# The output projection's layer norm: scaling and turning of one tile moved behind the statistics of later tiles

### What is the reference?

```python
merged = sum_b sigmoid(gate_b) * y_b                     # three branches
x1 = LN(ALPHA * x + merged @ w_out) * ln1_g + ln1_b      # the part that changes
f  = (silu(x1 @ w_ffn_gate) * (x1 @ w_ffn_up)) @ w_ffn_down
y  = LN(ALPHA * x1 + f) * ln2_g + ln2_b
```

### Which lines change?

ScalarE's copies of tile i-1 now stand behind the scaling of tile i, VectorE's gain of tile i-1 behind the variance of tile i, and the rows of tile i-3 (not i-2) are turned. Tiles 6 and 7 are turned inside the feed-forward, ahead of its second token group; tile 8 ahead of the third, as before. GpSimd's and the DMA queues' programs are as they were.

```diff
 # TensorE
                 x.then_inc(*o_pe("o", i, n))
-                if n == 3 and i >= 2:
-                    turn_x1(i - 2)
-            turn_x1(7)
+                if n == 3 and i >= 3:
+                    turn_x1(i - 3)
             for g in range(NG):
                 for x, (c, gi) in enumerate(f_chunks(g)):
                     o, n = TG[gi]
                     if g == 0 and x in (0, 2, 4):
+                        if gi == 1:
+                            turn_x1(6)
+                            turn_x1(7)
                         if gi == 2:
                             turn_x1(8)
 # ScalarE
-            for i in range(NT):
-                norm(("o", i))
+            def rows_out(i):
                 a.wait_ge(*o_pool["b", "o", i])
                 if i >= 2:
                     a.wait_ge(*o_pe["xt", i - 2, 1])
                 copy(x1b[i % 2], R[i]).then_inc(*o_act("xb", i))
                 a.activation(R[i], R[i], AF.Copy, scale=ALPHA).then_inc(*o_act("rs", i))
-                if i >= 2:
-                    x1_turned(i - 2)
-            x1_turned(7)
+
+            for i in range(NT):
+                norm(("o", i))
+                if i >= 3:
+                    x1_turned(i - 3)
+                if i:
+                    rows_out(i - 1)
+            rows_out(8)
             f_items = [it for g in range(NG) for it in f_chunks(g)]
             for j, (c, gi) in enumerate(f_items):
                 n = TG[gi][1]
+                if j == 2:
+                    x1_turned(6)
+                    x1_turned(7)
                 if j == 4:
                     x1_turned(8)
 # VectorE; the old norm() did all of this in one go, the gain last
+            def o_gain(i):
+                v.wait_ge(*o_act["id", "o", i])
+                v.wait_ge(*ln_in["o"])
+                v.tensor_tensor(R[i], R[i], LNT[:, 0:2048], ALU.mult).then_inc(*o_dve("g", "o", i))
...
                 if n == 3:
-                    norm(("o", i))
-                    if i >= 2:
-                        x1_turned(i - 2)
-            x1_turned(7)
+                    ls = lst[i]
+                    v.wait_ge(*step_.now())
+                    v.bn_aggr(ls[:, 24:26], ls[:, 0:24]).then_inc(*step_())
+                    v.wait_ge(*step_.now())
+                    v.tensor_scalar(ls[:, 26:27], ls[:, 25:26], EPS, None, ALU.add).then_inc(*o_dve("var", "o", i))
+                    if i >= 3:
+                        x1_turned(i - 3)
+                    if i:
+                        o_gain(i - 1)
+                    v.wait_ge(*o_act["sq", "o", i])
+                    v.reciprocal(ls[:, 28:29], ls[:, 27:28]).then_inc(*step_())
+                    v.wait_ge(*step_.now())
+                    v.scalar_tensor_tensor(ls[:, 29:30], ls[:, 24:25], -1.0, ls[:, 28:29], ALU.mult, ALU.mult).then_inc(*o_dve("nb", "o", i))
+            o_gain(8)
...
                 for x, (c, gi) in enumerate(f_chunks(g)):
                     o, n = TG[gi]
+                    if g == 0 and x == 2:
+                        x1_turned(6)
+                        x1_turned(7)
                     if g == 0 and x == 4:
                         x1_turned(8)
```

More of the change, by code:

```diff
@@ L1067, in dve_program @@
                     v.tensor_tensor(mT[:, m, o:o + n], x0, x1, ALU.add).then_inc(*m_dve("m", m, gi))
[L1070 to L1083, removed]
             def x1_turned(i):
@@ L1095, in dve_program @@
                 v.wait_ge(*o_dve["r", i, n])
-                y = v.bn_stats(lst[i][:, n * 6:(n + 1) * 6], R[i][:, n * 512:(n + 1) * 512])
-                y.then_inc(*step_())
+                v.bn_stats(lst[i][:, n * 6:(n + 1) * 6], R[i][:, n * 512:(n + 1) * 512]).then_inc(*step_())
                 if n == 3:
-                    norm(("o", i))
-                    if i >= 2:
-                        x1_turned(i - 2)
-            x1_turned(7)
+                    ls = lst[i]
[12 more added lines that the diff above has]
+            o_gain(8)
             def f_add(g, n, i):
```

### What did one profiled run look like?

How to read it: one execution, slowest core, us unless ns; L and a number is a source line. 1 busy time by engine, 2 the same in 40 slices (tenths; PEclk the granted TensorE clock), 3 DMA queues, 4 the chain that set the end, 5 groups by cost and what they waited for, 6 DMA issues and landing times.

```text
span 3023.7 us, 44631 instructions; the slowest of 8 cores (2997.2 to 3023.7 us)
## 1 busy us (share of the span) xinstructions
PE 2720.2 (90%) x16268; PEld 1455.8 (48%) x16496; DVE 935.5 (31%) x2157; ACT 506.1 (17%) x1039; POOL 417.0 (14%) x501
## 2 busy tenths in 40 slices
PE   5997899998959749999999987889999999999995
PEld 3654565554434435545555543345445445545542
DVE  2435555555612422222222215411211121121137
ACT  1212222232112421111111103400000000000002
POOL 1002211121410011111111002300000000000005
PEclk9998999999979979999999998899999999999997
DMA  9694544454497453344444372252353153253323
GB/s 155 88 152 120 123 116 120 108 118 112 85 181 130 91 84 56 66 69 70 70 70 70 63 152 75 74 99 52 60 94 66 31 109 64 40 99 67 65 39 125
DMA packets 85233, 274.20 MB, mean 91 GB/s; under 512 B 7712, under 2 KB 26144, under 8 KB 74912
## 3 DMA queue, kind: packets, MB, share of 16 engines
q0 software_dynamic: 69072, 205.64, 40.3%
q1 hardware_dynamic: 15952, 65.71, 6.3%
HBM read 447.05 MB, written 29.88 MB: 158 GB/s over the span
## 4 chain that ended last, share of the span: by engine, by line
PE 75%; DMA 9%; DVE 6%; issue 4%; ACT 2%; POOL 2%; DVEq 0%; another core or an unknown queue 0%; POOLq 0%; ACTq 0%; SPq 0%
PE ps L633 22%; PE ps L592 21%; PE ps L642 11%; PE ps L421 6%; PE ps L368 6%; PE ps L391 2%; DMA arena<-x_own 2%; DMA arena<-w_mem 1%; PE ps L544 1%; DMA arena<-ckT 1%; PE ps L481 1%; DMA arena<-sgu_wT 1%; POOL arena L1200 1%; DMA arena<-state 1%; ACT arena L648 1%
## 5 line engine op out<-in xcount | busy, mean ns | idle before, releaser
L633 PE MATMUL ps<-arena 128*128 128x512 bf16 (+1 forms) x4145 | 687.6, 326 | 12.2 <-DMA arena<-w_gu 6.6
L592 PE MATMUL ps<-arena 128*128 128x512 bf16 (+1 forms) x3792 | 625.5, 325 | 24.4 <-DMA arena<-w_mix 21.3
L633 PEld LDWEIGHTS ps<-arena 128*128 128x128 bf16 x4224 | 355.6, 98 | 344.4 <-issue 14.5
L592 PEld LDWEIGHTS ps<-arena 128*128 128x128 bf16 x3840 | 322.5, 98 | 327.4 <-issue 26.2
L642 PE MATMUL ps<-arena 128*128 128x512 bf16 x1552 | 340.7, 379 | 1.7
L421 PE MATMUL ps<-arena 128*128 128x512 bf16 x1104 | 258.5, 384 | 20.2 <-ACT arena L691 17.5
L1139 DVE TENSOR_TENSOR arena<-arena,ps 128x512 bf16<-128x512 f32 x132 | 73.1, 554 | 619.6 <-PE ps L633 608.4
L642 PEld LDWEIGHTS ps<-arena 128*128 128x128 bf16 x1584 | 154.8, 98 | 185.9
L828 ACT ACTIVATE arena<-ps 128x512 f32<-128x512 f32 x132 | 64.6, 490 | 871.2 <-PE ps L633 871.2
L368 PE MATMUL ps<-arena 128*128 128x384 bf16 x1024 | 177.6, 331 | 33.7 <-DMA arena<-w_ret 33.7
L421 PEld LDWEIGHTS ps<-arena 128*128 128x128 bf16 x1152 | 113.8, 99 | 142.1 <-issue 24.1
(11 more groups left out here) (153 smaller groups left out, 2141.5 us busy)
## 6 DMA issues: line engine op xcount, KB each, us to landing
arena<-w_gu POOLq DMA_DIRECT2D x88, 512.0 KB, 8.2
arena<-w_mix POOLq DMA_DIRECT2D x160, 256.0 KB, 8.5
arena<-w_ret POOLq DMA_DIRECT2D x8, 3072.0 KB, 25.7
arena<-w_fd POOLq DMA_DIRECT2D x16, 1152.0 KB, 10.3
arena<-state SPq DMA_DIRECT2D x16, 1024.0 KB, 5.4
st_s<-arena SPq DMA_DIRECT2D x16, 1024.0 KB, 8.8
arena<-w_ret POOLq DMA_DIRECT2D x8, 1536.0 KB, 15.7
arena<-w_mem POOLq DMA_DIRECT2D x4, 2048.0 KB, 36.8
```

The source lines that it names most:

```text
L592: x = t.matmul(over(p, gi) if src is xT else p[:, 0:n], w[:, k % 8, :], toks(src, k, gi), start=k == 0, stop=k == nk - 1)
L633: x = t.matmul(p[:, 0:n], wgu[(2 * c + q) % 6][:, k, :], mT[:, k, o:o + n], start=k == 0, stop=k == 15)
```

### How fast was the old version?

| | before |
|---|---|
| time, median of 3 runs | 3031.72 us (lowest 3026.24) |
| profiled execution, time | 3025.41 us |
| its span, slowest core | 3023.7 us (other cores 2997.2 to 3021.1) |
| TensorE busy | 2720.2 us, 90% |
| VectorE, ScalarE, GpSimd busy | 31%, 17%, 14% |
| mean granted TensorE clock, cores 0 to 7 | 0.959 to 0.965 |

### Did it help?

The kernel now needs 0.55% less time.

The changed kernel takes 3014.73 us (median of 6 runs; lowest 3011.02) beside 3034.06 us for the kernel before (median of 6, run with it); the ratio is 0.9945 with a 95% interval of 0.9933 to 0.9958. It is faster by about 17 us (0.55%), half of the 34 us that were forecast, and 3014.73 us lies just above the stated range of 2978 to 3014. (Ratios leave out runs in which one die ran at a lower clock than the other; the medians hold them all.)

What follows compares the result with a forecast made beforehand. TensorE was to become the projection's bound at 11.3 us per tile. 45 us won, less 2 for turnings, 7 of idle TensorE and 2 for clock, left 34 off about 3029: 2995 us, range 2978 to 3014.

Steps and rivals of the forecast that it cites:

- a chain through the engines: Output projection before the change: a chain through four engines, not TensorE, spaces ScalarE's square roots 14.72 us apart per tile.
- 8.5 us per tile for the three engines together: Projection after the change: VectorE, ScalarE and GpSimd need 8.5 us per tile, estimated from busy times with short waits.
- the feed-forward starts 45 us earlier: End of projection: eighteen blocks and six turnings take 67.6 us from 1831.84, so feed-forward begins near 1899.5, not 1944.33.
- about 11 us come back at the second token group: Feed-forward's second token group: 2 us for turning tiles 6 and 7, 7 of idle TensorE, 2 for lower clock.
- the 2 us for the clock: Feed-forward's second token group: after TensorE's idle time a lower clock costs perhaps 2 us more.
- The slower case: Projection tiles still move at 14.72 us, plus a 7 us wait and two turnings: about 3039 us; over 2% slower 0.02.

### Why was the prediction wrong by half?

**Main cause.** The change makes VectorE's last small step of each tile's norm (two 128x1 inputs in SBUF) start just behind GpSimd's bias of the tile before, and the step waits until that bias has ended: 4.49 us instead of 0.16. With the step written so that it has one tensor in SBUF and a per-partition scalar, and nothing else altered, it takes 0.21 us, and the stage from the projection's first matmul to the feed-forward's third token group takes 187.6 us, against 202.0 in the changed kernel and 218.8 before. With GpSimd's bias cut into four adds of 512 columns instead, the step, left as it is, takes about 1.1 us (median; at most 1.26), and each add 1.25. So the new order is worth 31 us in this stage and the wait takes back 14.4; 16.8 are left, and the whole kernel gained 16.7.

**That a chain through the engines, with ScalarE waiting 7.29 us for GpSimd's bias, set the pace before, and not TensorE: right.** ScalarE's bf16 copy no longer waits for the bias in the changed kernel, and the time from tile to tile fell from 14.72 us to 12.30.

**"8.5 us per tile for the three engines together", so TensorE becomes the bound at 11.3: this step failed.** The 11.3 us are TensorE's three blocks and one turning; the 8.5 were made up of busy times and short waits. But those busy times came from a trace in whose projection VectorE's steps with two SBUF inputs and GpSimd's bias never ran at the same time. In the new order they do: VectorE's tile takes 12.29 us, 4.33 of them in the stretched step, and VectorE paces the projection. Without the 4.33 it is 7.96, inside the 8.5; and with the one-input step the tiles follow each other every 11.26 us, with TensorE the bound as argued.

**That the feed-forward starts 45 us earlier: too much.** It was 35.0. The forecast meant a start 1899.5 - 1755.4 = 144.1 us after the projection's. The cores' median is 152.6 in the changed kernel and 144.6 with the one-input step: the sum was right for a kernel without the wait.

**That about 11 us come back at the second token group (2 for two turnings, 7 of idle TensorE, 2 for a lower clock): the right kind of cost, too small for the changed kernel.** From the feed-forward's start to its third token group it is 49.4 us instead of 31.2, so 18.2 come back; on the slowest core TensorE is idle for 2.78 and then 10.98 us. With the one-input step 11.8 come back, so most of the excess is the same wait, which makes the last tile's norm late. On one core of that run the idle time was 8.72 us, and the second group's 64 matmuls took 16.53 us at a mean granted clock of 0.84; with ScalarE's two copies of tile 8's rows put behind the first SiLUs as well, they took 13.97 us at 1.00 behind 1.91 us of idling. So the 2 us for the clock were about right, and most of the idle time came from ScalarE's order at this place, not from the turnings. With the copies put behind the SiLUs alone the kernel took 0.9922 of the time before; with both edits 0.9861.

**Taken together.** With the one-input step the forecast's two terms, 45 us won and 11 given back, measured 43.0 and 11.8, and the stage gained 31.2 us beside the 34 forecast. One wait that was put at nothing thus accounts for nearly all of the miss in this stage. The whole kernel's time bounds it less closely: that kernel took 0.9914 of the time before (0.9886 to 0.9943), which is 17 to 35 us less.

**The slower case, tiles still at 14.72 us and a time of about 3039, did not come.** Its idea, that gain and bias go on blocking work across engines, did, in a form that it did not name: not by a semaphore but inside an instruction.

**It could have been read beforehand.** The final norm, which the change doesn't touch, already has the order "gain, bias, next small step". These rows are from the end of the timeline of the kernel before:

```profile
3000.59 4.50 POOL L1316 TENSOR_TENSOR arena<-arena 128x2048 f32<-128x2048 f32 x1 [2.36 <-DVE arena L1128]
...
3004.51 0.60 DVE L1123 SCALAR_TENSOR_TENSOR arena<-arena 128x1 f32<-128x1 f32 x1
3005.03 2.28 DVE L1128 TENSOR_TENSOR arena<-arena 128x2048 f32<-128x2048 f32 x1
...
3007.46 4.49 POOL L1316 TENSOR_TENSOR arena<-arena 128x2048 f32<-128x2048 f32 x1 [2.37 <-DVE arena L1128]
3007.47 6.63 DVE L1128 TENSOR_TENSOR arena<-arena 128x2048 f32<-128x2048 f32 x1 [0.16 <-ACT arena L833]
```

The same gain takes 2.28 us with no bias beside it and 6.63 when it starts 0.01 us behind one: 4.49 + 2.28 is 6.77, nearly the two in a row. The small step there (L1123) lasts 0.60 us instead of 0.16: it starts 0.58 us before the end of a bias (3005.09) and ends with it (3005.11).

The Trainium skill, page "SBUF — State Buffer", section "Who interferes with whom", states that a VectorE instruction with two SBUF inputs contends with a GpSimd instruction that reads SBUF, and that the ports which the two engines share are an exclusive lock. These traces agree: the step takes 4.49 us behind a bias of 4.51, and 1.04 behind a piece of 1.25. The same section of the Trainium skill has VectorE instructions with at most one SBUF input free of it, outside certain fast modes. The traces agree there too: 0.21 us for the one-input step, and 0.69 (0.67 to 0.69 elsewhere) for the residual add, whose second input lies in PSUM, both under a running bias.

### What carries over to other kernels?

Before adding up busy times for a new order, list which instructions will newly run at the same time, and look for a place in the old trace where the same two already do; a duration measured alone need not hold beside another engine's instruction. A VectorE instruction with two SBUF inputs, however small, should not stand right behind the start of a long GpSimd instruction: give it a per-partition scalar in place of the second tensor, or cut the GpSimd work into pieces. When work is moved over the end of a stage, read what each engine's program has ahead of the first thing that the next stage waits for; here two row copies stood ahead of two SiLUs.

### What did the runs show of the hardware?

- The wait between VectorE and GpSimd is not idle time in the profile. It lengthens the waiting instruction (0.16 to 4.49 us), so VectorE looked busy 14.27 of 15 us, and its busy time in the whole kernel rose by 27.9 us without one instruction more.
- The size of the operand didn't matter: one value per partition waited 4.3 us, and the 128x2048 gain of the final norm as long (6.63 us instead of 2.28). The length of GpSimd's instruction did: the step took 4.5 us behind the whole bias, about 1.1 us (median) with pieces of 1.25.
- A per-partition scalar read from SBUF beside one tensor did not wait (0.21 us). GpSimd's instruction was always an add of two tensors in SBUF; other forms were not tried.
